# RWKV layer input of the first tile in pairs of chunks, with its key products in four column groups

## The edit

Tile 0's layer input is made in four pairs of chunks in place of two groups of four, with one raise of `s_xm` for each pair. TensorE takes each pair as it comes and multiplies it into the first four column groups; the transposes of tile 1 follow, and then the last four column groups over all chunks. The second half of tile 1's statistics moves behind tile 0's layer input. Waits on `s_xm` are renumbered for the two additional raises.

```diff
-        def residual_stats(v, link, st, t):
-            for h in range(2):
+        def residual_stats(v, link, st, t, halves=(0, 1)):
+            for h in halves:
                 v.wait_ge(s_res, 2 * (TT * st + t) + h + 1)
                 link(nc.vector.bn_stats(stat[:, h, :], PS[:, 2 * t + h, :]))
             link.sync()
...
                 v.wait_ge(s_tr, 4 * 2 + 2 * t + 1)
-                for k in range(4):
-                    link(V.tensor_scalar(xT[:, k, tile], PS[:, 4 + 2 * t, k * P:(k + 1) * P], LNT[:, 0, k:k + 1],
-                                         LNT[:, 1, k:k + 1], ALU.mult, ALU.add))
-                link.sync()
-                for h in range(2):
-                    ks = slice(4 * h, 4 * h + 4)
-                    if h:
+                size = 2 if t == 0 else 4
+                for k0 in range(0, KT, size):
+                    ks = slice(k0, k0 + size)
+                    if k0 < 4:
+                        for k in range(k0, k0 + size):
+                            link(V.tensor_scalar(xT[:, k, tile], PS[:, 4 + 2 * t, k * P:(k + 1) * P], LNT[:, 0, k:k + 1],
+                                                 LNT[:, 1, k:k + 1], ALU.mult, ALU.add))
+                        link.sync()
+                    elif k0 == 4:
                         v.wait_ge(r["input_turned"], t + 1)
                     if t == 0:
                         link(V.tensor_tensor(XX[:, ks, 1:P], xT[:, ks, 0:P - 1], xT[:, ks, 1:P], ALU.subtract))
...
-                    for k in range(4 * h, 4 * h + 4):
+                    for k in range(k0, k0 + size):
                         ins = V.scalar_tensor_tensor(out=XMIX[0][:, k, tile], in0=XX[:, k, tile], scalar=MU[:, MK_, k:k + 1],
                                                      in1=xT[:, k, tile], op0=ALU.mult, op1=ALU.add)
                     ins.then_inc(s_xm, 1)
...
             norm(0)
-            residual_stats(v, link, 1, 1)
+            residual_stats(v, link, 1, 1, (0,))
             layer_input(0)
+            residual_stats(v, link, 1, 1, (1,))
             norm(1)
             layer_input(1)
...
-            def keys_tile(t, k, n):
+            def keys_tile(t, k, n, start):
...
-                             start=(k == 0), stop=(k == KT - 1))
+                             start=start, stop=(k == KT - 1), skip_group_check=True)
                 return ins
 
             pe_transpose(pe, 2, 0)
             busy(6, 10)
             pe.wait_ge(s_vec, 16 * 12)
-            for n in range(KT):
+            for part in range(4):
+                pe.wait_ge(s_xm, part + 1)
+                for n in range(4):
+                    if part == 0 and n % 2 == 0:
+                        pe.wait_ge(s_rw[n // 2], RW0[n // 2] + 16)
+                    for k in range(2 * part, 2 * part + 2):
+                        ins = keys_tile(0, k, n, k == 0 and n == 0)
+            ins.then_inc(r["first_keys"], 1)
+            pe_transpose(pe, 2, 1)
+            for n in range(4, KT):
                 if n % 2 == 0:
                     pe.wait_ge(s_rw[n // 2], RW0[n // 2] + 16)
-                if n == 3:
-                    pe_transpose(pe, 2, 1)
                 for k in range(KT):
-                    if n == 0 and k % 4 == 0:
-                        pe.wait_ge(s_xm, k // 4 + 1)
-                    ins = keys_tile(0, k, n)
-                if n % 4 == 3:
-                    ins.then_inc(r["first_keys"], 1)
+                    ins = keys_tile(0, k, n, k == 0)
+            ins.then_inc(r["first_keys"], 1)
             for n in range(KT):
                 for k in range(KT):
                     if n == 0 and k % 4 == 0:
-                        pe.wait_ge(s_xm, k // 4 + 3)
-                    ins = keys_tile(1, k, n)
+                        pe.wait_ge(s_xm, k // 4 + 5)
+                    ins = keys_tile(1, k, n, k == 0)
                 ins.then_inc(s_pj, 1)
```

More of the change, by code:

```diff
@@ L1456, in pe_mix1 @@
                     if n == 0 and k % 4 == 0:
-                        pe.wait_ge(s_xm, k // 4 + 3)
-                    ins = keys_tile(1, k, n)
+                        pe.wait_ge(s_xm, k // 4 + 5)
+                    ins = keys_tile(1, k, n, k == 0)
                 ins.then_inc(s_pj, 1)
             pe.wait_ge(s_lw, 16 * 4)
-            pe.wait_ge(s_xm, 6)
+            pe.wait_ge(s_xm, 8)
             pe.wait_ge(s_pe, 4 + TK + 4)
@@ L1475, in pe_mix1 @@
             low_ranks(0)
-            pe.wait_ge(s_xm, 7)
-            heads_chunk(1, TR, 0, XMIX[0], 8)
+            pe.wait_ge(s_xm, 9)
+            heads_chunk(1, TR, 0, XMIX[0], 10)
             low_ranks(1)
@@ L1488, in pe_mix1 @@
             heads_chunk(1, TR, 3, XMIX[0])
-            pe.wait_ge(s_xm, 9)
+            pe.wait_ge(s_xm, 11)
             for n in range(4):
@@ L1493, in pe_mix1 @@
             pe.wait_ge(s_lg, 16 * 6)
-            pe.wait_ge(s_xm, 10)
+            pe.wait_ge(s_xm, 12)
             pe.wait_ge(r["key_norm_used"], 1)
```

## The computation

```python
def _rwkv7_mixer(x, mu, w_r, w_k, w_v, ...):
    b, s, d = x.shape
    xx = jnp.pad(x, ((0, 0), (1, 0), (0, 0)))[:, :-1] - x
    xr, xw, xk, xv, xa, xg = [x + xx * mu[i] for i in range(6)]
    ...
    k = xk @ w_k
    ...

for layer in range(DEPTH):
    ...
    x = _layer_norm(DN_ALPHA * x + mix, ln_mix_g[layer], ln_mix_b[layer])
    ff = _moe(x, ...)
    x = _layer_norm(DN_ALPHA * x + ff, ln_ffn_g[layer], ln_ffn_b[layer])
```

## Baseline

| | us |
| --- | --- |
| median of 3 runs (1338.71 to 1338.92) | 1338.84 |
| the profiled execution's own time | 1336.97 |
| its span | 1335.2 |
| PE busy | 1311.5 (98%) |
| DVE busy | 440.8 (33%) |
| share of PE in the chain that ended last | 95% |
| share of DVE in that chain | 3% |

### Profiler output for the unedited kernel

The page is one execution under the profiler, slowest core; times in us unless marked ns, Lnnn a source line. Parts: engine busy times, 40 slices in busy tenths (PEclk is TensorE's granted clock), DMA queues, the critical chain, the costliest instruction groups (busy, mean ns, idle before and its releaser), DMA issues.

```text
span 1335.2 us, 23483 instructions
## 1 busy us (share of the span) xinstructions
PE 1311.5 (98%) x9748; PEld 748.5 (56%) x9748; DVE 440.8 (33%) x956; ACT 264.6 (20%) x524; POOL 79.8 (6%) x122
## 2 busy tenths in 40 slices
PE   9999999999999999999999999999999999999997
PEld 8889444434434343438788998734444443444433
DVE  2245122222212222218663565422222222222213
ACT  1232211111111111113432330211111111111111
POOL 7312000000000000000002202100000000000001
PEclk9999999999999999999999999999999999999999
DMA  5697799999999999994643016798999999999993
GB/s 188 160 388 300 316 375 396 422 422 422 421 422 422 422 422 422 421 397 124 196 160 101 4 52 271 315 386 350 422 421 422 422 422 421 423 421 422 422 421 154
DMA packets 98821, 450.37 MB, mean 337 GB/s; under 512 B 16192, under 2 KB 45504, under 8 KB 49088
## 3 DMA queue, kind: packets, MB, share of 16 engines
q1 hardware_dynamic: 98752, 449.34, 83.7%
HBM read 448.26 MB, written 1.05 MB: 337 GB/s over the span
## 4 chain that ended last, share of the span: by engine, by line
PE 95%; DVE 3%; ACT 1%; issue 1%; DMA 0%; POOL 0%; DVEq 0%
PE PS L1900 32%; PE PS L1939 17%; PE PS L1947 10%; PE PS L1871 7%; PE PS L536 4%; PE PS L498 3%; PE PS L1409 2%; PE PS L1395 2%; PE PS L1434 2%; PE PS L1919 1%; PE PS L1911 1%; PE PS L1568 1%; PE PS L521 1%; PE PS L1584 1%; PE PS L1954 1%; PE PS L2020 1%
## 5 line engine op out<-in xcount | busy, mean ns | idle before, releaser
L2251 DVE TENSOR_TENSOR y_parts<-PS,y_parts 128x512 fp32r<-128x512 f32 x128 | 88.6, 692 | 216.8 <-ACT y_parts L2153 216.8
L2225 DVE SCALAR_TENSOR_TENSOR AR<-AR,PS 128x256 f32<-128x256 f32 x64 | 30.7, 480 | 386.2 <-ACT AR L2131 386.2
L1947 PE MATMUL PS<-y_parts,token_map 128*128 128x512 f32 x496 | 146.6, 417 | 0.0
L1900 PE MATMUL PS<-AR,xT 128*64 128x512 f32 x512 | 115.7, 593 | 5.6 <-issue 5.6
L1947 PEld LDWEIGHTS PS<-y_parts,token_map 128*128 128x128 f32 x496 | 83.5, 188 | 60.9 <-issue 50.3
L1939 PE MATMUL PS<-AR 128*64 128x512 f32 x512 | 116.9, 598 | 0.0
L1939 PE MATMUL PS<-RING,AR 128*64 128x512 f32 x496 | 116.9, 598 | 0.0
L1900 PE MATMUL PS<-AR 128*64 128x512 f32 x512 | 115.5, 592 | 0.0
L2153 ACT CAST y_parts<-PS 128x512 fp32r<-128x512 f32 x128 | 75.0, 586 | 171.9 <-PE PS L1939 171.9
L1900 PE MATMUL PS<-RING,AR 128*64 128x512 f32 x480 | 108.1, 592 | 0.0
L1900 PE MATMUL PS<-RING,xT 128*64 128x512 f32 x480 | 108.1, 592 | 0.0
(11 more groups left out here) (325 smaller groups left out, 1474.2 us busy)
## 6 DMA issues: line engine op xcount, KB each, us to landing
RING<-in_moe_w_gate SPq DMA_DIRECT2D x64, 1024.0 KB, 11.7
RING<-in_moe_w_up SPq DMA_DIRECT2D x64, 1024.0 KB, 13.8
AR<-in_moe_w_gate SPq DMA_DIRECT2D x64, 1024.0 KB, 13.0
AR<-in_moe_w_up SPq DMA_DIRECT2D x64, 1024.0 KB, 15.1
AR<-in_moe_w_down SPq DMA_DIRECT2D x64, 1024.0 KB, 13.8
RING<-in_moe_w_down SPq DMA_DIRECT2D x62, 1024.0 KB, 14.9
AR<-in_ab_w_in SPq DMA_DIRECT2D x16, 512.0 KB, 4.4
AR<-in_rw_w_o SPq DMA_DIRECT2D x4, 1024.0 KB, 5.4
```

Of the source, the lines that this page charges most:

```text
L1900: ins = nc.tensor.matmul(PS[s * B:(s + 1) * B, 4, :], gathered(k)[:, c:c + B], gate_and_up(slots[s])[:, k, :, :], start=(k == 0), stop=(k ...
L1947: ins = nc.tensor.matmul(PS[:, 2 * t + h, :], OHT[:, half, t, :], YS[:, n, h * 512:(h + 1) * 512], start=False, stop=True, skip_group_chec ...
L2225: nc.vector.scalar_tensor_tensor(out=HH[0:2 * B, :].rearrange("p (k j) -> p k j", k=FT), in0=by_row(SIL[0:2 * B, :]), scalar=GC[:, buf:buf ...
L2251: nc.vector.tensor_tensor(YS[:, 1, h * 512:(h + 1) * 512], PS[:, 5 + h, :], YS[:, 0, h * 512:(h + 1) * 512], ALU.subtract).then_inc(q["low ...
```

## Expected

The prediction took TensorE's waits for VectorE's mixed chunks as the bound: 1.13 and 0.67 us idle, 1.80 in all, of which 1.6 to 1.8 would be saved; 1338.84 - 1.7 = 1337.1 us, range 1336.3 to 1338.2.

## Measured

The edit hardly moved the run time (-0.18%).

| | before | after |
| --- | --- | --- |
| median, us (22 runs each) | 1338.74 | 1336.45 |
| lowest and highest run, us | 1336.64, 1340.84 | 1334.66, 1337.53 |
| span of the profiled execution, us | 1335.2 | 1333.0 |

The ratio after to before is 0.9982, with a 95% interval of 0.9976 to 0.9987. On 1338.74 us that is 2.4 us less, 1.7 to 3.2 (the medians differ by 2.29).

What follows compares the result with a forecast made beforehand.

Steps and rivals of the forecast that it cites:

- one term of the sum: TensorE's idle before tile 0's first and remaining key products: 1.13 and 0.67 us, 1.80 us in all to give back.
- What bounds the stretch: Tile 0's keys: TensorE waits for VectorE's mixed chunks; only 1.80 us can be given back, TensorE being fed from 612.26 on.
- That it takes both halves of the change: Tile 0's keys: each pair, used for four column groups, gives TensorE 1.79 us of work, so it need not wait.
- That VectorE's additional instructions cost nothing: Tile 0's layer input: small extra instructions lie on VectorE, off the path; a pair costs 2.01 us at most.
- the 3 us at which a loss was feared: Slower case: pairs cost VectorE near 3 us, tile 1 is normalised late, TensorE idles; time about 1340.0 us.
- That tile 1's normalisation would be later but in time: Tile 1 on VectorE: normalised at 616.14, before the four parts end at 616.53, so transposes find it ready.
- The size: Gain from TensorE's two waits before tile 0's keys: 1.6 to 1.8 us less.
- Carried to the end: Rest of the layer: all later work hangs on TensorE, so the 1.6 to 1.8 us reach the end.
- within 0.2%: Whole launch: time changes by no more than 0.2%, chance 0.88.
- faster by over 0.2%: Whole launch: time falls by more than 0.2%, chance 0.08.

## Looking back

### Why the forecast of 1337.1 us held, and which term was too small

The forecast was 1337.1 us, in a range of 1336.3 to 1338.2; 1336.45 was measured, inside by 0.15 us. That is less than the 0.7 us or so by which the measured gain is uncertain, so that the range held is in part luck: the mechanism was right, and one term of the sum was too small.

**What bounds the stretch: as forecast.** The forecast was that TensorE, between its fill (identity products ahead of the keys) and the keys of tile 1, waits twice for VectorE's mixed chunks, and that only this time can be won. After the change no wait is left there, and the time from the first fill record to the first key of tile 1 fell from 19.68 to 17.59 us. This is the main cause of the 2.4 us (1.7 to 3.2) that the launch became shorter.

**That it takes both halves of the change: implied in the forecast, shown by runs.** Pairs on VectorE with the old order on TensorE left the stretch at 19.69 us, because eight records (0.45 us by their starts, a record being one matmul as the profile lists it) are used up long before the next pair comes, 1.06 us or more after the one before. Four column groups with the old groups of four chunks gave 18.76 us: the second wait goes, the late start stays. Only pairs and column groups together reach 17.59.

**That VectorE's additional instructions cost nothing: as forecast.** A pair of chunks was priced at no more than 2.01 us and took 1.91, far from the 3 us at which a loss was feared. The pairs were to be ready before TensorE comes to them, and were, by about 0.55 us or more.

**That tile 1's normalisation would be later but in time: as forecast.** With half of its statistics moved behind the pairs it was put at 616.14 us against 616.53 for the end of the first four column groups. It came at 615.32 against 616.62 for the transposes. With its statistics put back in front, the kernel took 1336.65 us, as with the whole change (1336.45); that part of the diff brings nothing.

**The size: too small.** The sum took 1.6 to 1.8 us from the two idle times that the timeline prints, 1.13 + 0.67 = 1.80, and held these for all that the stretch can give back. The stretch gave 2.09. The step that failed is to take printed idle as what a pause costs. A key product's record is 273 ns long, as the view of its source line in the kernel after shows (least, median and greatest duration in ns, then first and last start):

```profile
L1437 PE MATMUL PS<-AR,RING x256: 272/273/323, 609.5 to 631.6; 128*64 128x128 f32 x128
```

Yet 128 of them in a row took 7.14 us, from 609.48 to the start of what follows at 616.62, so one starts every 56 ns or so. The profile ends a row where it models the end of its last record. For key products that is about 0.2 us after the place where the next one would have started, for the fill 0.07 (its row is 2.40 us long, and without a wait the keys start 2.33 us after it does). The printed idle begins only there. By starts in the kernel before, the first wait cost 3.53 us from the first fill record to the first key record (606.97 to 610.50), less the 2.33 that this takes after the change, when nothing waits: 1.20. The second cost 1.76 us from the first key record to the one behind the second wait (610.50 to 612.26), less 16 records of 0.056: 0.86. Together they make 2.06 us, which is the measured 2.09 but for 0.03. The run with the column groups alone measured the second on its own: 19.68 - 18.76 = 0.92 us, where the timeline printed 0.67. The Trainium skill's page "TensorE: Matmul & The Clock Gate", section "Step-by-step: what each phase is for", says that the drain of one matmul (the time its last column needs to leave the array) is hidden under the next, so that a stream costs its streaming time alone and only a matmul with nothing behind it shows its drain. The trace's 56 ns from start to start and 273 ns of a record fit that, though the 273 are modelled.

**Carried to the end: as forecast.** The last shared-expert products of the launch start 2.28 us earlier. In the other direction, a fill longer by 4.47 us delayed a stage 140 us further on by the same 4.47 us and made the launch 5.1 us longer (3.2 to 7.0) than the same chip's run of the change with statistics put back. Whether the 0.3 us by which the launch gained more than the stretch is anything but the spread of the runs stays open; the interval of the ratio holds 2.09 us.

**The chances.** Most was put on "within 0.2%". The ratio's middle is 0.18% below 1 and its interval, 0.13% to 0.24%, reaches across that bound, so the 0.08 put on "faster by over 0.2%" looks low. The 0.29 us missing from the sum (2.09 less 1.80) are part of the reason.

**One detail of the code.** The four column groups are summed side by side in one bank of PSUM, and only the very first product, in each half of the bank's rows, has its start flag set. The Trainium skill's page "PSUM — Partial Sum Buffer", section "The four PSUM rules", says why: two accumulations that are open at once in one bank and the same 32 partitions cannot both set it, since the second would clear the marks of the first, while a later group on other columns that starts without the flag finds its marks clear and overwrites. No run here tried the other way.

### What to carry to other kernels

Where a consumer waits for pieces, finer pieces are worth something only if it has enough work for each until the next one comes; reorder the consumer and split the producer together, and check with each alone. Here 0.45 us of work for pieces 1.06 to 1.82 us apart gained nothing, and 1.79 us for each gained 2.09. Price a pause of TensorE from starts (next start, less last start, less the usual distance of starts), not from the idle that the timeline prints: here 2.06 us for 1.80. Before an instruction is moved off a producer's path, look whether the consumer could have started earlier: here a fill of 2.4 us hid it.

### What the runs showed of the hardware

TensorE's granted clock fell in some executions and not in others, in a stage that no kernel here changed. In the run with pairs and moved statistics alone, windows of one microsecond (width, then busy time and count of TensorE, its weight loads, VectorE, ScalarE and GpSimd, then the granted clock, the DMA share and GB/s) and the timeline of the same run read:

```profile
747.00:748.00 1.00, 0.52 (x32) 0.53 (x34) 1.00 (x4) 0.00 (x0) 0.00 (x0) 1.00 0.00 0
748.00:749.00 1.00, 1.00 (x46) 0.94 (x39) 1.00 (x3) 0.75 (x3) 0.00 (x0) 0.69 0.08 16
749.00:750.00 1.00, 1.00 (x6) 1.00 (x6) 1.00 (x2) 0.83 (x3) 0.00 (x0) 0.50 0.00 0
750.00:751.00 1.00, 1.00 (x7) 1.00 (x6) 0.15 (x1) 0.73 (x2) 0.00 (x0) 0.50 0.00 0
751.00:752.00 1.00, 1.00 (x7) 0.93 (x5) 0.00 (x0) 0.73 (x2) 0.00 (x0) 0.60 0.00 0
```

```profile
747.48 1.32 PE L1592 MATMUL PS<-RING,AR 32*32 32x32 f32 x64 [0.61 <-DVE AR L1053]
748.73 3.44 PE L1601 MATMUL PS<-ident,AR 128*128 128x128 f32 x16
752.85 1.15 PE L1613 MATMUL PS<-AR,RING 64*64 64x64 f32 x32 [0.68 <-ACT AR L1276]
```

The same products in the timeline of the changed kernel, where the clock stayed at 1.00:

```profile
744.61 1.20 PE L1596 MATMUL PS<-RING,AR 32*32 32x32 f32 x64 [0.61 <-DVE AR L1053]
745.74 1.96 PE L1605 MATMUL PS<-ident,AR 128*128 128x128 f32 x16
748.98 1.15 PE L1617 MATMUL PS<-AR,RING 64*64 64x64 f32 x32 [1.27 <-ACT AR L1276]
```

TensorE had run 32x32 products with a wait of 0.61 us among them, in both. Where the clock fell to 0.50, 1.2 GHz of 2.4, sixteen transposes took 3.44 us for 1.96. These products took 1.5 us longer for it. Part of that went into a wait for ScalarE behind them, which shrank from 1.27 to 0.68 us: from the first of the 32x32 products shown to the first products behind that wait it was 5.37 us for 4.37 (747.48 to 752.85, and 744.61 to 748.98), so this fall of the clock cost 1.0 us, some 40% of what the change gains. From 740 to 800 us of the span the profiled executions had none (before, after, column groups alone), one (statistics put back) or two (pairs and moved statistics alone, longer fill) such falls. That fits runs of one kernel lying 2.4 to 4.6 us apart (7.3 with the longer fill), though no run here shows that it is the whole of that spread; and it is why the theories were told apart by a stretch of the timeline and not by the time alone.
